# A two-layer streaming encoder step in split fp32: zero products at the opening, x in quarters, the sliding keys' unit first, the forget gates' logarithm later

## The chip, the cores and the metric

The kernel runs on one core of a Trainium2 chip. The metric is the device time of one execution in microseconds (us); three executions of the kernel before were timed and one more was profiled.

## What is computed

Two layers are applied to 320 rows (256 of a prompt, 64 of a sample with caches of 128 rows). All data are fp32. Cut to what matters here:

```
for l in range(DEPTH):                       # DEPTH = 2
    qa, ka, va, qb, kb, vb, lf, ga, gb = project_in(x, w_in[l], b_f[l])   # one product, split by columns
    # lf = log_sigmoid(fz + b_f): 8 forget gates per row
    qa, ka = rope(qa, pos), rope(ka, pos)
    oa = sliding-window attention(qa, ka, va, sink)       # branch A, 8 query heads on 2 key heads
    ob = forgetting attention(qb, kb, vb, cumsum(lf))     # branch B, 8 heads
    y  = merge_out(oa, ob, ga, gb, w_pa[l], w_pb[l], w_o[l])
    x  = layer_norm(ALPHA * x + y)
    x  = layer_norm(ALPHA * x + conv_ffn(x, w_gate[l], w_up[l], ..., w_down[l]))
```

## The kernel before, in words

Activations are held transposed: eight chunks of 128 features by 320 rows. Each fp32 value is split in two parts, `hi` (rounded for the fast product mode) and `lo` (the rest), and a product is the sum of three: hi by hi, lo by hi, hi by lo. ScalarE (ACT) makes `hi`, VectorE (DVE) subtracts to make `lo`, for the activations and for every weight.

The weights are cut into **units** of 128 output columns, numbered per layer in the order of `unit_list()`: 0 to 2 are the forget gates, the sliding keys (`ka`) and values (`va`); 3 to 6 `qa`, 7 to 10 `kb`, 11 is empty, 12 to 15 `vb`, 16 to 19 `qb`, then gates, output and feed-forward. A unit is 24 matmuls of 320 columns (8 chunks by 3; the forget unit needs 16). Four slots hold weights: SyncE's queue (SPq) loads unit u into slot u % 4, ACT casts it (`hi_part`, L972), DVE makes the rest (`lo_part`, L1226), and TensorE (PE) uses it. Each engine runs its own list in order, by the same loop over units; during unit u, ACT and DVE first prepare unit u + 3, then empty the bank of unit u, then do the steps that `SCHEDULE` hangs on u:

- `scores(p)` at unit 8 + 3p: PE multiplies queries and keys of pair p; DVE takes maxima; ACT exponentiates; `soften` on DVE normalises.
- `turn(p)` at 10 + 3p: PE transposes the probabilities into three spare banks, t0 and t2 are copied out by ACT (L1101, L1104), t1 by DVE (L1480).
- `values(p)` at 12 + 3p.
- `logf` at 7: ACT computes Abs, Exp and Ln of the gates (the Ln needs another activation table), DVE the last subtraction; `logft` at 9 turns it for the store; `sums` make its running sums, wanted by `scores(4)` at unit 20.

Four of the eight banks are spare and rotate; `scores(1)` takes the banks of t0 and t1 of `turn(0)`, so PE waits for both copies. As unit 11 is empty, nothing stands on PE between `turn(0)`, at the end of unit 10, and `scores(1)`.

The opening: SPq loads an identity matrix, x in two halves (a prompt part and a sample part each) into `xin` (it lies in `gates`, the name in the rows), then the first three units' weights, twelve small inputs and unit 3. GpSimd (POOL) loads the rope tables and a 1,312 KB mask table (`const_b`) as soon as x is there. PE transposes x, 3 matmuls for each of 8 chunks (L746), through four banks, ACT and DVE copy and split them, and units 0 to 2 follow. The `TOP` steps (caches and parameters turned by PE) stand between unit 2 and unit 3.

Of the kernel before, what the change touches and what calls it, by code (L numbers as in the profile page):

```python
# [29 lines left out]
P = 128  # L30
# [42 lines left out]
F_LO = 32  # L73


def unit_list():

    units = [("forget", 0, KC), ("ka", 0, KC), ("va", 0, KC)]
# [69 lines left out]
at_unit(7, "logf", 0)  # L148
# [3 lines left out]
at_unit(9, "logft", 0)  # L152
# [11 lines left out]
for _k in range(4):  # L164
    at_unit(10 + 3 * _k, "sums", _k)
# [15 lines left out]
for _u in range(TOP, NU):  # L181
    for _s, _i in SCHEDULE.get(_u, []):
        if (_s, _i) == ("norm", 1):

            while len(USES) % 4 != 3:
                USES.append(None)
        if _s == "keys":
            USES += [("kv", t) for t in KEY_TILES]
            continue
        USES += [(k, _i) for k in {"logf": (), "rope": (), "sums": (), "root": (), "soften": (), "scores": ("s2", "s0", "s1"), "turn": ("t0", "t1", "t2"),  # L190
                                   "values": ("o",), "norm": ("mean", "square")}.get(_s, (_s,))]
# [49 lines left out]
def build(nc, A, O):  # L241
# [3 lines left out]
    with ExitStack() as ctx:  # L245
# [98 lines left out]
        id16 = cb[:, CB_ID:CB_ID + P]  # L344

# [5 lines left out]
        x_in = [sem("x_in0"), sem("x_in1")]  # L351
# [39 lines left out]
        set_once = sem("set_once")  # L391
# [65 lines left out]

        def spare(l, key):

            return bank[4 + USE[key] % 4], FIRST + n(l, USED[key], N_USES)  # L460
# [11 lines left out]
        def _(sp):  # L472

            sp.dma_start(cf[:, 0:CF_COS], A["const_f"][:, 0:CF_COS]).then_inc(matrices_in, 16)
            for half in range(2):
                cols = slice(half * DM // 2, (half + 1) * DM // 2)
                sp.dma_start(xin[:, 0:2, cols],
                             A["x_prompt"][0].rearrange("(t p) d -> p t d", p=P)[:, :, cols]).then_inc(x_in[half], 16)
                sp.dma_start(xin[0:TS, 2, cols], A["x_sample"][0][:, cols]).then_inc(x_in[half], 16)

            def columns(w, l, c0, width=P):
                return w[l].rearrange("(c p) e -> p c e", p=P)[:, :, c0:c0 + width]

# [23 lines left out]
            for l in range(DEPTH):  # L507
                for u in range(NU):
# [13 lines left out]
                    kind, i, c = UNITS[u]  # L522
                    slot = u % SLOTS


                    sp.wait_ge(lo_made, unit_n(l, u + 1))
                    flat = raw[:, slot, :]
                    dst = flat.rearrange("p (c e) -> p c e", e=P)
                    if kind == "qa":

                        for g in range(2):
                            sp.dma_start(dst[:, :, g * HD:(g + 1) * HD],
                                         columns(A["w_in"], l, C_QA + (i + 4 * g) * HD, HD)).then_inc(landed[slot], 16)
                    elif kind == "pab":
                        wa = A["w_pa"][l].rearrange("(g t p) e -> g p t e", g=2, p=HD)
                        for g in range(2):
                            sp.dma_start(dst[g * HD:(g + 1) * HD, 0:4, :],
                                         wa[g, :, :, i * P:(i + 1) * P]).then_inc(landed[slot], 16)
                        sp.dma_start(dst[:, 4:8, :], columns(A["w_pb"], l, i * P)).then_inc(landed[slot], 16)
                    elif kind == "down":  # L540
                        k0, k1 = DOWN_CHUNKS[c]
                        sp.dma_start(dst[:, 0:k1 - k0, :],
                                     columns(A["w_down"], l, i * P)[:, k0:k1, :]).then_inc(landed[slot], 16)
                    else:
                        w, c0 = {"ka": ("w_in", C_KA), "va": ("w_in", C_VA), "kb": ("w_in", C_KB),
                                 "vb": ("w_in", C_VB), "qb": ("w_in", C_QB), "ga": ("w_in", C_GA), "forget": ("w_in", C_F),
                                 "gb": ("w_in", C_GB), "wo": ("w_o", 0), "gate": ("w_gate", 0),
                                 "up": ("w_up", 0)}[kind]
                        sp.dma_start(dst, columns(A[w], l, c0 + i * P)).then_inc(landed[slot], 16)
# [23 lines left out]
        def _(pool):  # L573
# [4 lines left out]
            pool.wait_ge(x_in[1], 32)  # L578
            pool.dma_start(cf[:, CF_COS:CF_ALL], A["const_f"][:, CF_COS:CF_ALL]).then_inc(tables_in, 16)
# [64 lines left out]
        def _(pe):  # L644
# [15 lines left out]
            def claim_tile(l, tile):  # L660
# [5 lines left out]
                elif at >= 4:  # L666
                    pe.wait_ge(*tile_released(l, TILES[at - 4]))
                return tile_bank(l, tile)
# [34 lines left out]
            def unit(l, u):  # L703
# [5 lines left out]
                fresh = {("forget", 0): (x_split, lambda k: n(l, k + 1, 2 * KC)),  # L709
                         ("pab", 0): (o_split, lambda k: n(l, k + 1, PAIRS) + 1),  # L710
# [38 lines left out]
            def step(l, kind, i):  # L749
# [56 lines left out]
                elif kind == "shift":  # L806

                    pe.wait_ge(r_ready, n(l, KC * i + 1, 2 * KC))
                    b = claim(l, ("shift", i))
# [103 lines left out]
            pe.wait_ge(matrices_in, 16)  # L913
            for o in range(KC):
                if o % (KC // 2) == 0:
                    pe.wait_ge(x_in[2 * o // KC], 32)
                if o >= 4:
                    pe.wait_ge(x_copied[o % 2], o // 2 - 1)
# [705 lines left out]
```

## Time and profile before

| | |
|---|---|
| time, median of 3 runs | 956.37 us (956.13 to 960.84) |
| the profiled execution's own time | 958.38 us |
| its span, first to last instruction | 956.6 us |
| PE busy | 925.4 us (97%) |
| DVE / ACT busy | 597.8 us (62%) / 497.5 us (52%) |
| mean granted TensorE clock | 0.990 |
| moved by DMA | 133.97 MB |

PE is busy nearly all the time, so the end moves with anything that lengthens or shortens PE's own list or its waits. The busy time of matmuls overlaps: the distance from start to start is what a product costs.

### The profile page before, as it was taken

The numbers are of one execution on the slowest core, as the hardware profiler recorded it, in microseconds if no ns is written. First come the engines' busy times: TensorE is split into PE (matmuls) and PEld (weight loads), VectorE is DVE, ScalarE is ACT, GpSimd is POOL, SyncE is SP. The second block draws the span as 40 slices with busy tenths as digits, with TensorE's granted clock in tenths as the row PEclk, the third lists the DMA queues.
The fourth block names the chain that finished last, engine by engine and source line by source line (L and its number), as shares of the span: only waits on it lengthen the run. The fifth ranks groups of instructions, "written<-read, shape, count | busy, mean of one in ns | idle before, by whom it ended". The sixth has DMA issues, their size and how long they took to land.

```text
span 956.6 us, 16348 instructions
## 1 busy us (share of the span) xinstructions
PE 925.4 (97%) x6470; PEld 895.9 (94%) x6470; DVE 597.8 (62%) x1210; ACT 497.5 (52%) x945; POOL 27.8 (3%) x43
## 2 busy tenths in 40 slices
PE   7999999999999999999989999999989999999994
PEld 5989999998999999999989999899989999999994
DVE  4775654578876666545487664448777666655444
ACT  4864554435855556533388545445467555554220
POOL 2000000000000000000000000000000000000002
PEclk9999999999999999999999999999999999999998
DMA  9745434454365455445734453345527455456421
GB/s 265 187 130 143 111 89 132 136 151 133 105 179 162 138 155 152 142 143 157 171 85 127 119 164 104 95 133 155 145 58 223 135 155 154 143 151 192 141 80 56
DMA packets 258053, 133.97 MB, mean 140 GB/s; under 512 B 22486, under 2 KB 254938, under 8 KB 257850
## 3 DMA queue, kind: packets, MB, share of 16 engines
q1 hardware_dynamic: 256218, 127.84, 47.8%
q0 software_dynamic: 1760, 5.09, 1.5%
q8 instruction: 52, 0.85, 0.4%
q14 instruction: 23, 0.19, 0.1%
HBM read 128.47 MB, written 4.57 MB: 139 GB/s over the span
## 4 chain that ended last, share of the span: by engine, by line
PE 96%; DVE 2%; ACT 1%; DMA 0%; issue 0%; SPq 0%; DVEq 0%
PE bank L676 28%; PE bank L677 27%; PE bank L678 27%; PE bank L746 3%; PE bank L908 2%; PE bank L692 1%; PE bank L698 1%; PE bank L695 1%; PE bank L867 1%; PE bank L863 1%; PE bank L860 1%; DVE roped_b L1504 1%; PE bank L882 1%; DVE raw L1268 0%; DMA gates<-in_x_sample 0%; ACT probs L1089 0%
## 5 line engine op out<-in xcount | busy, mean ns | idle before, releaser
L676 PE MATMUL bank<-act_hi,w_hi 128*128 128x320 f32 x1312 | 411.7, 314 | 0.0
L677 PE MATMUL bank<-act_lo,w_hi 128*128 128x320 f32 x1312 | 405.6, 309 | 0.0
L678 PE MATMUL bank<-act_hi,w_lo 128*128 128x320 f32 x1312 | 405.4, 309 | 0.0
L1226 DVE TENSOR_TENSOR w_lo<-raw,w_hi 128x1024 fp32r<-128x1024 f32 (+1 forms) x236 | 283.9, 1204 | 110.2 <-ACT w_hi L972 109.8
L972 ACT CAST w_hi<-raw 128x1024 fp32r<-128x1024 f32 (+1 forms) x236 | 244.2, 1035 | 162.2 <-PE bank L678 154.5
L676 PEld LDWEIGHTS bank<-act_hi,w_hi 128*128 128x128 f32 x1312 | 246.5, 188 | 2.7 <-DVE w_lo L1226 0.3
L677 PEld LDWEIGHTS bank<-act_lo,w_hi 128*128 128x128 f32 x1312 | 246.6, 188 | 0.2
L678 PEld LDWEIGHTS bank<-act_hi,w_lo 128*128 128x128 f32 x1312 | 246.5, 188 | 0.0
L676 PE MATMUL bank<-h_hi,w_hi 128*128 128x320 f32 x352 | 109.7, 312 | 0.0
L678 PE MATMUL bank<-h_hi,w_lo 128*128 128x320 f32 x352 | 108.8, 309 | 0.0
L677 PE MATMUL bank<-h_lo,w_hi 128*128 128x320 f32 x352 | 108.8, 309 | 0.0
L1303 DVE COPY tails<-a_ext 128x2 f32<-128x2 f32 x88 | 10.5, 165 | 90.3 <-ACT conv L1022 90.3
L676 PEld LDWEIGHTS bank<-h_hi,w_hi 128*128 128x128 f32 x352 | 66.1, 188 | 0.1
L677 PEld LDWEIGHTS bank<-h_lo,w_hi 128*128 128x128 f32 x352 | 66.1, 188 | 0.1
L678 PEld LDWEIGHTS bank<-h_hi,w_lo 128*128 128x128 f32 x352 | 66.1, 188 | 0.0
L1016 ACT COPY a_ext<-bank 128x256 f32<-128x256 f32 x44 | 16.4, 372 | 95.0 <-PE bank L678 89.8
L1089 ACT ACTIVATE probs<-bank,nmax 128x128 f32<-128x128 f32 (+2 forms) x80 | 32.5, 421 | 46.0 <-DVE nmax L1456 23.6
L1009 ACT ACTIVATE gates<-bank 128x320 f32<-128x320 f32 x32 | 14.2, 444 | 54.0 <-PE bank L678 54.0
L676 PE MATMUL bank<-o_hi,w_hi 128*128 128x320 f32 x128 | 39.6, 309 | 0.0
L677 PE MATMUL bank<-o_lo,w_hi 128*128 128x320 f32 x128 | 39.6, 309 | 0.0
L678 PE MATMUL bank<-o_hi,w_lo 128*128 128x320 f32 x128 | 39.6, 309 | 0.0
L1456 DVE TENSOR_REDUCE nmax<-bank 128x1 f32<-128x128 f32 (+2 forms) x80 | 22.6, 350 | 25.1 <-PE bank L882 25.1
(204 smaller groups left out, 971.4 us busy)
## 6 DMA issues: line engine op xcount, KB each, us to landing
raw<-in_w_in SPq DMA_DIRECT2D x62, 512.0 KB, 3.9
raw<-in_w_gate SPq DMA_DIRECT2D x44, 512.0 KB, 3.8
raw<-in_w_up SPq DMA_DIRECT2D x44, 512.0 KB, 4.3
raw<-in_w_down SPq DMA_DIRECT2D x32, 448.0 KB, 3.8
raw<-in_w_o SPq DMA_DIRECT2D x16, 512.0 KB, 3.9
raw<-in_w_down SPq DMA_DIRECT2D x16, 512.0 KB, 4.1
raw<-in_w_in SPq DMA_DIRECT2D x16, 256.0 KB, 5.5
raw<-in_w_pa SPq DMA_DIRECT2D x32, 128.0 KB, 2.9
```

Source lines behind the costliest of these rows:

```text
L676: pe.matmul(out, wh, hi[:, k0 + c, :], start=begin and c == 0, stop=False)
L677: pe.matmul(out, wh, lo[:, k0 + c, :], start=False, stop=False)
L678: mm = pe.matmul(out, wl, hi[:, k0 + c, :], start=False, stop=end and c == n_chunks - 1)
L746: return pe.transpose(out, src, id32[0:rows, 0:rows])
L908: mm = pe.matmul(b[rows, c0:c1], values_of(v, vc), probs_of(hd), start=start, stop=stop, skip_group_check=True)
L972: sc.copy(w_hi[:, slot, :, :].rearrange("p c e -> p (c e)")[:, 0:w], raw[:, slot, 0:w]).then_inc(hi_made, credit(u))
L1009: sc.activation(gates[:, i + (KC if kind == "gb" else 0), :], b[:, 0:TOK], ACT.Tanh, scale=0.5).then_inc(copied, 1)
L1016: sc.copy(e[:, 2:2 + TP], b[:, 0:TP])
L1089: ins = sc.activation(pr[:, at:at + w], src, ACT.Exp, bias=nmax[:, i, g:g + 1], accum_out=den[:, i, g:g + 1])
L1226: ve.tensor_tensor(w_lo[:, slot, :, :].rearrange("p c e -> p (c e)")[:, 0:w], raw[:, slot, 0:w], hi.bitcast(F32), ALU.subtract).then_inc(l ...
L1303: ve.tensor_copy(tails[:].rearrange("p (s r j) -> p s r j", s=2, r=2)[:, s, :, i], e[:, last:last + 2]).then_inc(tail_copied, 1)
L1456: ins = ve.tensor_reduce(nmax[:, i, g:g + 1], b[:, c0:c0 + w], AX.X, ALU.max, negate=True)
```

## The change

1. The opening. PE first does nine products of a zeroed tile `blank` (128x512, bf16), then transposes of x, three and two more zero products, and the products of unit 0 are interleaved chunk by chunk. x comes in quarters, its sample part by ACT's own DMA issues; the first weights go out right after the first quarter. The transposes rotate through six banks, and ACT and DVE split straight from the bank (the plain copy `xT` comes after). Units 0 and 1 are cast and split in halves. The mask table is issued only once the bank of `va` has been copied.
2. The order of units 0 to 2 becomes `ka`, `va`, `forget`.
3. In the second layer ACT prepares units 4 to 6 one unit earlier.
4. `logf` falls in two: ACT's part `logs` at unit 9 and DVE's `logf` at unit 10 (both were at 7); `logft` goes from 9 to 13, `sums` from 10, 13, 16, 19 to 12, 13, 15, 18.

```
-    units = [("forget", 0, KC), ("ka", 0, KC), ("va", 0, KC)]
+    units = [("ka", 0, KC), ("va", 0, KC), ("forget", 0, KC)]
...
-at_unit(7, "logf", 0)
+at_unit(9, "logs", 0)
+at_unit(10, "logf", 0)
...
-at_unit(9, "logft", 0)
+at_unit(13, "logft", 0)
...
-    at_unit(10 + 3 * _k, "sums", _k)
+    at_unit((12, 13, 15, 18)[_k], "sums", _k)
...
+        blank = cb[:, 0:512]
...
+            sp.dma_start(cf[:, 0:CF_MEAN], A["const_f"][:, 0:CF_MEAN]).then_inc(matrices_in, 16)
+            prompt_in(0)
+            weights_in(0, 0)
+            for q in range(1, QUARTERS):
+                prompt_in(q)
...
-            pool.wait_ge(x_in[1], 32)
-            pool.dma_start(cf[:, CF_COS:CF_ALL], A["const_f"][:, CF_COS:CF_ALL]).then_inc(tables_in, 16)
+            pool.wait_ge(x_in[QUARTERS - 1], 32)
+            pool.dma_start(cf[:, CF_MEAN:CF_ALL], A["const_f"][:, CF_MEAN:CF_ALL]).then_inc(tables_in, 16)
+            pool.wait_ge(copied, COPIED[("va", 0)])
             pool.dma_start(cb_wide, A["const_b"]).then_inc(masks_in, 16)
...
+            def turn_x(o):
+
+                if o % TILES_IN == 0:
+                    pe.wait_ge(x_in[o // TILES_IN], 32)
+                if o >= X_BANKS:
+                    pe.wait_ge(x_split, o - X_BANKS + 1)
+                    pe.wait_ge(x_copied[o % 2], (o - X_BANKS) // 2 + 1)
                 for t in range(3):
...
+            def keep_warm(count):
+
+                for k in range(count):
+                    pe.matmul(bank[1][:], blank[:, 0:P], blank[:], start=True, stop=True)
...
+            pe.wait_ge(blank_set, 1)
+            keep_warm(WARM_UP)
+            pe.wait_ge(matrices_in, 16)
+            turn_x(0)
+            turn_x(1)
+            keep_warm(3)
+            by_hi(0, 0)
+            by_hi(0, 1)
+            turn_x(2)
+            turn_x(3)
+            by_lo(0, 0)
+            by_lo(0, 1)
+            keep_warm(2)
+            turn_x(4)
+            turn_x(5)
+            for c in (2, 3):
+                by_hi(0, c)
+                by_lo(0, c)
+            turn_x(6)
+            turn_x(7)
...
+                    elif l > 0 and u < GROUP:
+
+                        hi_part(l, u + AHEAD + 1)
...
+            for q in range(QUARTERS):
+                cols = slice(q * DM // QUARTERS, (q + 1) * DM // QUARTERS)
+                act.dma_start(xin[0:TS, 2, cols], A["x_sample"][0][:, cols]).then_inc(x_in[q], 16)
...
+            ve.memset(blank, 0.0).then_inc(blank_set, 1)
```

What the change moves, first on ACT at units 7 to 10 of either layer. Before, the three functions of the gates (on `fe`, with their table load) stand between the copies of units 7 and 8 (`kT`), ahead of the exponentials (`probs,den`) of `scores(0)`:

```order
L994 COPY kT<-bank 128x320
L1075 ACTIVATE fe<-fz 8x320
L1076 ACTIVATE fe<-fe 8x320
L1077 ACT_TABLE_LOAD
L1077 ACTIVATE fe<-fe 8x320
L994 COPY kT<-bank 128x320
L1089 ACT_TABLE_LOAD
L1089 ACTIVATE probs,den<-bank,nmax 128x128
```

In the change, from the last instruction of `scores(0)` on:

```order
L1163 ACTIVATE sink_e<-sink_e 128x5
L1041 CAST w_hi<-raw 128x1024
L1063 COPY kT<-bank 128x320
L1144 ACTIVATE fe<-fz 8x320
L1145 ACTIVATE fe<-fe 8x320
L1146 ACT_TABLE_LOAD
L1146 ACTIVATE fe<-fe 8x320
L1041 CAST w_hi<-raw 128x1024
L1063 COPY kT<-bank 128x320
L1170 COPY probs_t<-bank 128x384
L1173 COPY probs_t<-bank 96x256
```

The four instructions on `fe` now stand behind `scores(0)`, ahead of the cast for unit 13, of the copy of unit 10 and of the copies t0 and t2 of `turn(0)`.

On DVE the same place, before, from the last operation of `soften(0)` to the copy t1 of `turn(0)`:

```order
L1473 TENSOR_SCALAR probs<-probs,rden 128x192
L1226 TENSOR_TENSOR w_lo<-raw,w_hi 128x1024
L1430 COPY logf_t<-bank 128x16
L1431 COPY logf_t<-bank 64x8
L1226 TENSOR_TENSOR w_lo<-raw,w_hi 128x1024
L1480 COPY probs_t<-bank 128x384
```

and in the change:

```order
L1569 TENSOR_SCALAR probs<-probs,rden 128x192
L1322 TENSOR_TENSOR w_lo<-raw,w_hi 128x1024 x2
L1499 SCALAR_TENSOR_TENSOR logf<-fz,fe 8x320
L1576 COPY probs_t<-bank 128x384
```

The copies of `logf_t` have gone to unit 13, and the subtraction for `logf`, once ahead of `scores(0)`, stands between the second `w_lo` (unit 13's) and the copy t1.

On PE the opening; before, it starts on the transposes of x and does all of them ahead of any product (the first of each kind):

```order
L746 MATMUL bank<-cf,gates 128x128 x2
L746 MATMUL bank<-cf,gates 128x64
```

and in the change:

```order
L949 MATMUL bank<-cb 128x512 x9
L766 MATMUL bank<-cf,gates 128x128 x2
L766 MATMUL bank<-cf,gates 128x64
L766 MATMUL bank<-cf,gates 128x128 x2
L766 MATMUL bank<-cf,gates 128x64
L949 MATMUL bank<-cb 128x512 x3
L956 MATMUL bank<-act_hi,w_hi 128x320
L957 MATMUL bank<-act_lo,w_hi 128x320
L956 MATMUL bank<-act_hi,w_hi 128x320
L957 MATMUL bank<-act_lo,w_hi 128x320
```

`cb` is here the zeroed tile; two chunks are transposed, and the first products of unit 0 (`ka`) follow before chunk 2.

## Rows read from the trace of the kernel before

**Rows 1.** Page: the chain that ended last, by engine.

```profile
PE 96%; DVE 2%; ACT 1%; DMA 0%; issue 0%; SPq 0%; DVEq 0%
```

**Rows 2.** Waits of PE, whole run: us in total, times, longest.

```profile
PE bank L860 <- ACT probs_t L1104: 1.0, 2, 0.5
```

**Rows 3.** Windows: length, busy (x count) by engine, PEclk, DMA share, GB/s.

```profile
0.00:9.05 9.05, 2.88 (x10) 1.58 (x11) 2.24 (x8) 2.45 (x5) 0.20 (x4) 1.00 0.72 210
13.60:19.10 5.50, 4.97 (x19) 4.97 (x20) 3.73 (x6) 2.99 (x5) 0.32 (x1) 1.00 1.07 350
```

**Rows 4.** Timeline of PE, opening: start, us, what.

```profile
6.17 7.35 PE L746 MATMUL bank<-cf,gates 128*128 128x128 f32 x24 [6.17 <-DMA gates<-in_x_sample]
...
19.72 0.31 PE L676 MATMUL bank<-act_hi,w_hi 128*128 128x320 f32 x1
19.86 0.31 PE L677 MATMUL bank<-act_lo,w_hi 128*128 128x320 f32 x1
...
25.88 0.71 PE L746 MATMUL bank<-cf,kcache 128*128 128x128 f32 x5
...
27.28 0.41 PE L676 MATMUL bank<-act_hi,w_hi 128*128 128x320 f32 x1
```

**Rows 5.** DMA issues at 2.86, 15.19 and 10.11 us: size, us to landing.

```profile
gates<-in_x_sample SPq DMA_DIRECT2D x1, 128.0 KB, 6.2
raw<-in_w_in SPq DMA_DIRECT2D x1, 256.0 KB, 7.0
kv<-in_const_b POOLq DMA_DIRECT2D x1, 1312.0 KB, 8.6
```

**Rows 6.** Timeline of ACT and DVE, opening: the parts of unit 3's weights.

```profile
22.26 1.05 ACT L972 CAST w_hi<-raw 128x1024 fp32r<-128x1024 f32 x1 [5.67 <-DMA raw<-in_w_in]
...
23.34 1.22 DVE L1226 TENSOR_TENSOR w_lo<-raw,w_hi 128x1024 fp32r<-128x1024 f32 x1 [5.30 <-ACT w_hi L972]
```

**Rows 7.** Timeline of ACT, layer 0, units 7 to 10.

```profile
45.83 0.47 ACT L1075 ACTIVATE fe<-fz 8x320 f32<-8x320 f32 x1
...
46.81 1.28 ACT L1077 ACT_TABLE_LOAD   x1
48.11 0.47 ACT L1077 ACTIVATE fe<-fe 8x320 f32<-8x320 f32 x1
...
52.47 0.37 ACT L1089 ACTIVATE probs<-bank,nmax 128x128 f32<-128x128 f32 x1 [1.72 <-DVE sink_e L1462]
...
55.50 0.45 ACT L994 COPY kT<-bank 128x320 f32<-128x320 f32 x1
55.82 1.08 ACT L972 CAST w_hi<-raw 128x1024 fp32r<-128x1024 f32 x1
58.44 0.43 ACT L994 COPY kT<-bank 128x320 f32<-128x320 f32 x1 [1.54 <-PE bank L678]
```

**Rows 8.** Timeline of DVE, layer 0, units 9 and 10.

```profile
57.67 1.21 DVE L1226 TENSOR_TENSOR w_lo<-raw,w_hi 128x1024 fp32r<-128x1024 f32 x1
59.09 0.56 DVE L1480 COPY probs_t<-bank 128x384 f32<-128x384 f32 x1 [0.22 <-PE bank L746]
```

**Rows 9.** Timeline of PE, layer 0: `logft`, `turn(0)` and the start of `scores(1)`.

```profile
54.41 0.28 PE L747 MATMUL bank<-cf,logf 8*64 8x8 f32 x2
58.24 1.03 PE L746 MATMUL bank<-cf,probs 128*128 128x128 f32 x8
59.80 0.49 PE L860 MATMUL bank<-kT,qT 64*128 64x128 f32 x4 [0.53 <-ACT probs_t L1104]
```

**Rows 10.** First norm of layer 0: timeline of PE, and one window.

```profile
235.05 1.47 PE L746 MATMUL bank<-cf,kT 128*128 128x128 f32 x12
237.82 0.55 PE L746 MATMUL bank<-cf,kT 128*128 128x128 f32 x3 [1.30 <-ACT kv L1069]
240.03 0.39 PE L692 MATMUL bank<-act_hi,w_hi 128*128 128x320 f32 x1 [1.66 <-ACT act_hi L1130]
240.00:260.00 20.00, 19.96 (x124) 19.77 (x125) 15.44 (x38) 16.57 (x32) 2.36 (x4) 0.91 0.30 95
```

More of the change, by code:

```diff
@@ L189 @@
             continue
-        USES += [(k, _i) for k in {"logf": (), "rope": (), "sums": (), "root": (), "soften": (), "scores": ("s2", "s0", "s1"), "turn": ("t0", "t1", "t2"),
+        USES += [(k, _i) for k in {"logs": (), "logf": (), "rope": (), "sums": (), "root": (), "soften": (), "scores": ("s2", "s0", "s1"), "turn": ("t0", "t1", "t2"),
                                    "values": ("o",), "norm": ("mean", "square")}.get(_s, (_s,))]
@@ L521, in _ @@
                         continue
[L522 to L549, printed above, removed]
+                    if l + u > 0:
+                        weights_in(l, u)
             def y_store(t, half):
@@ new lines, in by_lo @@
+            def by_lo(u, c):
+                pe.wait_ge(half_lo, 2 * u + 1 + c // (KC // 2))
+                mm = pe.matmul(bank[u][:, 0:TOK], w_lo[:, u, c, :], act_hi[:, c, :], start=False, stop=c == KC - 1)
+                if c == KC - 1:
+                    mm.then_inc(unit_used, 1)
+            pe.wait_ge(blank_set, 1)
[5 more added lines that the diff above has]
+            by_hi(0, 0)
@@ new lines, in _ @@
+            by_hi(0, 1)
[11 more added lines that the diff above has]
+            turn_x(7)
+            for c in range(4, KC):
+                by_hi(0, c)
+                by_lo(0, c)
+            for c in range(KC):
+                by_hi(1, c)
+            for c in range(KC):
+                by_lo(1, c)
@@ L929, in _ @@
                 else:
-                    for u in range(GROUP):
-                        unit(l, u)
+                    unit(l, 2)
                     for kind, i in SCHEDULE[TOP]:
@@ L1071, in step @@
             def step(l, kind, i):
-                if kind == "logf":
+                if kind == "logs":
                     act.wait_ge(z_ready, n(l, 1, 1))
@@ L1573, in _, with lo_halves @@
-            for u in range(1, SLOTS):
+            ve.memset(w_hi[:, AT[("forget", 0)], :, :].bitcast(F32), 0.0).then_inc(set_once, 1)
+            def lo_halves(u):
+                for part in range(2):
+                    cols = slice(part * KC * P // 2, (part + 1) * KC * P // 2)
+                    dve.wait_ge(half_hi, 2 * u + part + 1)
+                    ve.tensor_tensor(w_lo[:, u, :, :].rearrange("p c e -> p (c e)")[:, cols], raw[:, u, cols],
+                                     w_hi[:, u, :, :].rearrange("p c e -> p (c e)")[:, cols].bitcast(F32),
+                                     ALU.subtract).then_inc(half_lo, 1)
+                dve.wait_ge(half_lo, 2 * (u + 1))
+                dve.sem_inc(lo_made, 1)
@@ new lines, in x_lo, with x_plain @@
+            def x_lo(o):
+                dve.wait_ge(x_hi_made, o + 1)
+                ve.tensor_tensor(act_lo[:, o, :], x_bank(o), act_hi[:, o, :].bitcast(F32),
+                                 ALU.subtract).then_inc(x_split, 1)
+            def x_plain(o):
+                ve.tensor_copy(xT[:, o, :], x_bank(o)).then_inc(x_copied[0], 1)
+            x_lo(0)
+            x_lo(1)
+            lo_halves(0)
+            x_plain(0)
+            for o in range(2, KC):
+                x_lo(o)
+            lo_halves(1)
@@ L1574, in _ @@
+            for o in range(2, KC, 2):
+                x_plain(o)
+            for copied_by in x_copied:
+                dve.wait_ge(copied_by, KC // 2)
+            dve.sem_inc(var_ready, 2)
+            for u in range(2, SLOTS):
                 lo_part(0, u)
```

117 lines of the change are left out of this document (76 added, 41 removed).

## The prediction

> **What bounds the kernel now.** I read the page first: the chain that ended last is PE for 96% [rows 1]. So the question is where PE waits or runs slowly, and which of those places the change touches. The waits of PE show one inside the attention, twice in the run, 0.5 us each: `scores(1)` of either layer [rows 2]. The windows and timeline of the opening show the rest. PE starts at 6.17 us, when the sample part of the first half of x is there. It spends 7.35 us on 24 transposes, 0.31 us each [rows 4]; the same kind of transpose costs 0.12 us in the first norm (12 in 1.47 us) [rows 10]. The 19 products that follow start 4.97 / 19 = 0.26 us apart, the next ones 0.145 us [rows 3, 4]. 320 columns in 0.26 us are the 1.2 GHz level and 0.145 us is the 2.4 GHz one. The granted clock reads 1.00 in both stretches, so here the spacing tells more than that column. Unit 3, the first that the change leaves alone, starts at 27.28 us [rows 4]; what comes after is a chain of PE work in either kernel, and a gain at 27.28 reaches the end unless something takes it back.
>
> **The opening, PE's side.** By 9.05 us 210 GB/s times 9.05 us = 1,900 KB (here 1 KB is 1,000 bytes) have moved, and the last quarter of x stands behind the identity matrix (66 KB), x (1,311 KB) and unit 0's weights (524 KB): 1,900 KB. So I expect the last quarter at 9 to 10 us, as late as x is now (its last part lands at 2.86 + 6.2 = 9.06 [rows 5]). I take 9.7. The gain is that by then six of eight chunks are turned, their products are under way, and no four-bank rotation is in the way. The last two chunks take 6 x 0.12 = 0.7 us, their copy and subtraction 1 to 2 us, and unit 0 ends near 12.6. `va` is 24 x 0.145 = 3.5 us, with some waiting for its weights 16.2; `forget` 16 x 0.145 = 2.3: 18.5; the steps at `TOP` cost 27.28 - 25.88 = 1.4 [rows 4]: PE wants unit 3 at about 20.0.
>
> This takes the 2.4 GHz level from about 12 us on. The zero products start once the tile is set, in the second microsecond, and their 9 x 512 columns are 3.8 us at 1.2 GHz, over by about the time that the first quarter is there; the later five cost 1 to 2 us, mostly while PE waits for the splits. No row of before shows the clock under zero products. If they do nothing and the level rises at 19.1 as now, 24 of `va` and 16 of `forget` run at up to 0.26: some 3 us more, and PE wants unit 3 near 22.8.
>
> **The opening, the weights' side.** The cast of unit 3's weights starts at 22.26 after ACT has waited 5.67 us for the DMA, and the second part ends at 23.34 + 1.22 = 24.56 [rows 6]. The DMA engines are full in this stretch (share 1.07, 350 GB/s [rows 3]) and 1,312 KB of it are the mask table, issued at 10.11 and landed at 18.7 [rows 5]. The change holds the table back: 1,343 KB / 350 GB/s = 3.8 us at most; I take 3.5, so unit 3 lands near 18.7 and is split by 21.1. The later of the two sides is this one: unit 3 at 21.2, a gain of 27.28 - 21.2 = **6.1 us**. Bounds: 2.7 us if the split is ready at 24.56 as now (the issue queue, not the bytes, sets it; its second half was issued at 15.19 and took 7.0 [rows 5]), 7.3 us if PE's side alone counts. The table now lands among units 5 to 7; PE wants them 6 us earlier too, so they have little slack, but the bytes moved by then are the same. The table itself would be there near 23.5 + 8.6 + 2.4 (its cast to bf16) = 34.5; PE's first use, `scores(0)`, is at about 43.
>
> The sample part of x goes out on ACT's queue. The Trainium skill ("DMA: Bandwidth & Descriptors", Issuing engines are not separate DMA queues) says that this saves issue time and no bandwidth. By that, the parts of the first quarter come together earlier only because they are issued earlier and are smaller; the row [rows 5] of the small part that landed last agrees, and the term above counts no bandwidth for it.
>
> **The logarithm of the gates.** What goes from ahead of `scores(0)` frees nothing: ACT waits there 1.72 us for DVE's maxima [rows 7], which wait for PE. Where it comes to, it costs. On the clock of before, layer 0: ACT's copy of unit 9 is followed at 55.82 by the cast of unit 13 [rows 7]. Now Abs, Exp, table load and Ln come first, 48.11 + 0.47 - 45.83 = 2.75 us, and the cast runs from 58.5 to 59.6. DVE's `w_lo` of unit 13 (57.67 before [rows 8]) waits for it: 59.6 + 1.21 = 60.8; then `logf`, 0.45 by the 8x320 rows of ACT; then the copy t1, 0.56: 61.75. PE takes it up 0.15 us later, as before (59.09 + 0.56 = 59.65, then 59.80 [rows 8, 9]): `scores(1)` at 61.9. `logft` is gone from unit 9 (0.49 us, ending at 54.69 [rows 9]), so `turn(0)` ends at 58.24 - 0.49 + 1.03 = 58.8. PE stands for 3.1 us where it stood for 0.53. `logft` comes back at unit 13 at the same price. Cost: 2.55 us a layer, **5.1 us** in all. Nothing hides it, because unit 11 is empty. Bounds: nothing, if DVE's order there matters less than it looks; 2.75 + 1.28 = 4.0 a layer, 8 in all, if the whole block and the second table load show. On the price of the switch page and row differ. The table load took 1.28 us and Ln began at 48.11, right behind it [rows 7]. The Trainium skill ("ScalarE: Activation LUTs", What ACT_TABLE_LOAD costs) adds 1.38 us of draining to each switch: by the page the block would be 4.1 us, the total 2 x 1.4 = 2.8 us higher (an estimate from that page). The row decides.
>
> **The clock at that wait.** In the norm PE has, from 235.05 on, only transposes and idle stretches of 1.30 and 1.66 us; it resumes at 240.03, and the granted clock of the next 20 us is 0.91 [rows 10]: 0.09 x 20 / 0.5 = 3.6 us at the 1.2 GHz level. At 0.26 instead of 0.145 a product, 44% of that is lost: 1.6 us. The new stretch, transposes, 3.1 us idle, then small products, is much like it, and at its present 0.53 us the clock stays up. I count one fall in the two layers, **1.6 us**; bounds none and both, 3.2.
>
> **Other edits.** The earlier casts in layer 1 feed units behind the group of three, which holds PE far longer than a cast takes, and PE does not wait there now: 0. The new places of `sums` end at unit 18, ahead of `scores(4)` at 20: 0; `logft`'s copies on DVE have unit 14 as cover.
>
> **The sum.** -6.1 + 5.1 + 1.6 = +0.6 us on the profiled execution's own 958.38, which is 2.0 above the median: 956.37 + 0.6 = 957.0. Its own range is 953.5 to 960. What a measurement of this kernel tells from no change is about 0.5%, 4.8 us.
>
> **Rivals.**
> - The logarithm's move costs nothing (under 1 us in all), because something ahead of `turn(0)` is earlier than in my replay. For it: the engines have slack on average. Against: both lists are in order, and rows 7 and 8 leave 1.5 us, not 2.75. Time: 956.37 - 6.1 = 950.3.
> - The opening is bound by the issue queue and gives 2.7: 956.37 - 2.7 + 5.1 + 1.6 = 960.4.
> - The zero products do not raise the clock (the change doesn't do what its opening is for): the opening gives 27.28 - 22.8 = 4.5, and the sum is 956.37 - 4.5 + 5.1 + 1.6 = 958.6.
> - Slower: the wait at `scores(1)` is as long as the whole block, 4.0 a layer, and the clock falls each time (3.2): 956.37 - 6.1 + 8 + 3.2 = 961.5. It decides from a wait of 4.5 us on; ACT's copy t0, which I have near 60.3, would have to be the last, behind a table load.
>
> **How the numbers follow.** The forecast 0.60, then the rivals 0.14, 0.09, 0.10, 0.07 in this order. Faster by over 0.5% (under 951.6) holds most of the first rival and a corner of the forecast: 0.17. Slower (over 961.2) holds the last and a corner of the second: 0.09. The rest is 0.74. The range reaches from just under the first rival's upper part to the edge of the second: 951.0 to 960.6.
>
> **What would show it.** In the changed profile: PE's spacing 0.145 already in unit 0 (0.26 kills the clock's part); unit 3's first product near 21 (24.5 kills the weights' part); `scores(1)` with an idle stretch of 3 us behind DVE's copy t1 or ACT's in each layer (under 1 us kills the largest doubt, and the kernel is then faster); a clock of 0.50 in a stretch behind it in one or both layers. The prediction is wrong if the opening gives more than 8 us, or if the wait at `scores(1)` does not appear.

## The result, and the profile after

The changed kernel takes **965.04 us** (median of 7 executions, 962.99 to 965.82) where the kernel before took 957.7 (7 executions, 956.13 to 960.84; the three known at the time of the prediction are among them). The ratio is 1.0073 [1.0056, 1.009]: slower by 0.7%, and outside the forecast range of 951.0 to 960.6. The profiled execution took 965.04, its span is 963.2 (956.6 before).

The waits of PE in the changed kernel (line waited for: us in total, times, longest):

```profile
PE bank L881 <- DVE probs_t L1576: 7.2, 2, 4.1
PE bank L713 <- ACT act_hi L1199: 5.9, 3, 2.6
PE bank L766 <- ACT kv L1138: 2.6, 2, 1.3
```

The first row is `scores(1)`, which was 1.0 in all [rows 2] and is 7.2 now: 4.1 in layer 0 and 3.1 in layer 1. The wait of 6.2 us for the sample part of x [rows 4] is gone. The other two rows, the waits in the norms, are as they were.

The opening on PE's timeline (start, us, what):

```profile
1.56 4.02 PE L949 MATMUL bank<-cb 128*128 128x512 bf16 x9 [1.56 <-DVE cb L1647]
...
5.38 1.29 PE L766 MATMUL bank<-cf,gates 128*128 128x128 f32 x6
6.60 0.82 PE L949 MATMUL bank<-cb 128*128 128x512 bf16 x3
7.96 0.39 PE L956 MATMUL bank<-act_hi,w_hi 128*128 128x320 f32 x1 [0.55 <-ACT w_hi L1246]
8.19 0.31 PE L957 MATMUL bank<-act_lo,w_hi 128*128 128x320 f32 x1
8.34 0.31 PE L956 MATMUL bank<-act_hi,w_hi 128*128 128x320 f32 x1
...
21.43 0.71 PE L766 MATMUL bank<-cf,kcache 128*128 128x128 f32 x5
...
22.83 0.41 PE L697 MATMUL bank<-act_hi,w_hi 128*128 128x320 f32 x1
```

Nine zero products start about 0.42 us apart; the later three take 0.82 in all, and the fp32 products of unit 0 are 0.145 apart from 8.2 us on, a spacing that was reached only behind 19.1 us before [rows 3, 4]. The zero products do raise the clock, from the 1.2 GHz level to the 2.4 GHz one. Unit 3 starts at 22.83 instead of 27.28: 4.45 us are won here.

Layer 0 where the logarithm stands now, first ACT, then DVE, then PE:

```profile
53.42 1.28 ACT L1146 ACT_TABLE_LOAD   x1
54.72 0.47 ACT L1146 ACTIVATE fe<-fe 8x320 f32<-8x320 f32 x1
55.09 1.03 ACT L1041 CAST w_hi<-raw 128x1024 fp32r<-128x1024 f32 x1
```

```profile
56.15 1.23 DVE L1322 TENSOR_TENSOR w_lo<-raw,w_hi 128x1024 fp32r<-128x1024 f32 x1 [1.95 <-ACT w_hi L1041]
57.29 0.47 DVE L1499 SCALAR_TENSOR_TENSOR logf<-fz,fe 8x320 f32<-8x320 f32 x1
57.70 0.54 DVE L1576 COPY probs_t<-bank 128x384 f32<-128x384 f32 x1
```

```profile
53.28 1.03 PE L766 MATMUL bank<-cf,probs 128*128 128x128 f32 x8
58.38 0.80 PE L881 MATMUL bank<-kT,qT 64*128 64x128 f32 x4 [4.07 <-DVE probs_t L1576]
...
62.48 0.47 PE L698 MATMUL bank<-act_lo,w_hi 128*128 128x320 f32 x1
62.75 0.47 PE L699 MATMUL bank<-act_hi,w_lo 128*128 128x320 f32 x1
```

Read it backwards: `scores(1)` waits for DVE's copy t1, which stands behind `logf` and `w_lo`; `w_lo` waited 1.95 us for ACT's cast; the cast stands behind table load and Ln. After the wait the products are 0.27 us apart: 1.2 GHz, a granted clock of 0.50. This document calls such a stretch a fall. The windows of PE alone behind the wait (length, busy, granted clock, DMA share, GB/s), layer 0, then layer 1:

```profile
56.00:58.00 2.00, 0.00 (x0) 0.71 0.71 211
58.00:60.00 2.00, 1.62 (x10) 0.50 0.73 189
...
62.00:64.00 2.00, 2.00 (x10) 0.59 0.29 83
```

```profile
530.00:532.00 2.00, 2.00 (x10) 0.50 0.98 260
...
534.00:536.00 2.00, 2.00 (x14) 0.83 0.04 8
```

**The ledger.** It compares when PE starts the same step in the two traces. The rows of the kernel before, then of the changed kernel: `values(0)` of layer 0, `scores(1)` and `values(0)` of layer 1.

```profile
65.08 0.99 PE L908 MATMUL bank<-probs_t,kv 128*64 128x128 f32 x16
...
525.61 0.49 PE L860 MATMUL bank<-kT,qT 64*128 64x128 f32 x4 [0.52 <-ACT probs_t L1104]
...
530.89 0.99 PE L908 MATMUL bank<-probs_t,kv 128*64 128x128 f32 x16
```

```profile
66.04 0.99 PE L929 MATMUL bank<-probs_t,kv 128*64 128x128 f32 x16
...
528.63 0.80 PE L881 MATMUL bank<-kT,qT 64*128 64x128 f32 x4 [3.10 <-DVE probs_t L1576]
...
536.65 0.99 PE L929 MATMUL bank<-probs_t,kv 128*64 128x128 f32 x16
```

The changed kernel's start less that of before: unit 3 -4.45; `scores(1)` of layer 0 at 58.38 against 59.80 [rows 9], so -1.42; `values(0)` of layer 0 +0.96; `scores(0)` of layer 1 +1.06; `scores(1)` +3.02; `values(0)` +5.76; end +6.6. The wait of layer 0 took 3.0 (net of `logft`, which left that place), its slow stretch 2.4, the wait of layer 1 2.0, its slow stretch 2.7, and the two `logft` at their new place 0.6 each. That is 11.2; the stretches with the norms give 0.2 back, and 4.45 were won.

### The profile page after: what moved, and what is told of

Same layout as the page of the kernel before. It is cut to its first block, busy times and chain, and to the rows that moved or that the text cites. A ratio compares the mean times of both kernels' runs of the same rounds, so it can differ in the third digit from the quotient of the medians.

```text
span 963.2 us, 16405 instructions
## 1 busy us (share of the span) xinstructions
PE 930.6 (97%) x6484; PEld 898.3 (93%) x6484; DVE 598.8 (62%) x1213; ACT 497.9 (52%) x947; POOL 27.8 (3%) x43
## 4 chain that ended last, share of the span: by engine, by line
PE 89%; DVE 3%; ACT 3%; SPq 2%; DMA 1%; issue 1%; DVEq 0%
PE bank L697 26%; PE bank L698 26%; PE bank L699 26%; PE bank L929 2%; PE bank L766 2%; PE bank L713 1%; DMA raw<-in_w_in 1%; PE bank L719 1%; PE bank L716 1%; ACT w_hi L1041 1%; PE bank L888 1%; PE bank L884 1%; ACT probs L1158 1%; PE bank L881 1%; SPq L530 1%
## 5 line engine op out<-in xcount | busy, mean ns | idle before, releaser
L1399 DVE COPY tails<-a_ext 128x2 f32<-128x2 f32 x88 | 10.4, 164 | 90.2 <-ACT conv L1091 90.2
```

What stands on the lines that cost most here:

```text
L1399: ve.tensor_copy(tails[:].rearrange("p (s r j) -> p s r j", s=2, r=2)[:, s, :, i], e[:, last:last + 2]).then_inc(tail_copied, 1)
```

## The experiments

Theory A: the logarithm's new place costs about 10 us, as in this ledger, and the opening is worth its 4 us. The rivals put part of the loss elsewhere. Four kernels ran first, beside 17 executions of the kernel before, median 956.86 (mean 957.6).

**1. The logarithm back, the rest changed.**

```
-at_unit(9, "logs", 0) ... at_unit(10, "logf", 0)
+at_unit(7, "logs", 0) ... at_unit(7, "logf", 0)
-at_unit(13, "logft", 0)
+at_unit(9, "logft", 0)
-    at_unit((12, 13, 15, 18)[_k], "sums", _k)
+    at_unit(10 + 3 * _k, "sums", _k)
```

> The changed kernel with its opening, its unit order and its earlier casts in layer 1, but the logarithm, its transposes and the running sums at their old units (7, 9, 10, 13, 16, 19). Theory A (all of the loss is the logarithm's place, the opening is a pure gain of 4.45 us): no wait over 0.6 us at scores(1), clock 0.990, time 957.7 - 4.4 = 953.3 us (952 to 955). Theory B (the late mask table and the late units 5 and 6, not the logarithm, hold ACT and DVE back at scores(1)): a wait of 2 us or more stays in layer 0 alone, time 956 to 959.

Measured 960.92 (6 executions, 957.79 to 961.49), ratio 1.004 [1.0025, 1.0055]. The miss is 7.6 us: with the new opening alone the kernel was slower than before, in this handful (experiment 6 repeats it). The profiled execution was the fastest of the six, 957.79, so it can't explain their median; it shows one thing that went wrong. `scores(1)` waits 0.5 in both layers, which is what theory A wanted and theory B did not, but the opening has lost its clock. ACT, PE, and PE's windows:

```profile
8.38 1.14 ACT L1246 CAST w_hi<-raw 128x512 fp32r<-128x512 f32 x2 [1.36 <-DMA raw<-in_w_in]
```

```profile
9.14 0.60 PE L956 MATMUL bank<-act_hi,w_hi 128*128 128x320 f32 x1 [1.83 <-ACT w_hi L1246]
9.54 0.47 PE L957 MATMUL bank<-act_lo,w_hi 128*128 128x320 f32 x1
9.81 0.47 PE L956 MATMUL bank<-act_hi,w_hi 128*128 128x320 f32 x1
```

```profile
8.00:9.00 1.00, 0.00 (x0) 0.92 1.13 337
9.00:10.00 1.00, 0.86 (x3) 0.50 1.18 296
...
18.00:19.00 1.00, 1.00 (x5) 0.50 1.24 227
19.00:20.00 1.00, 1.00 (x8) 0.96 1.32 223
```

Unit 0's weights were cast 1.2 us later than in the profile of the changed kernel (at 8.38, behind a wait for the DMA, against 7.20 without one). PE stood for 1.83 us instead of 0.55, and the clock won by the zero products was gone till 19 us, when the kernel before has it too. The steps at `TOP` start at 26.74, 0.9 later than before, and stay 0.9 late through the attention of layer 0.

**2. The move of the logarithm alone, in the kernel before** (the edit of 1 the other way round, on the kernel before).

> The kernel before with nothing but the logarithm, its transposes and the running sums at the new units. Theory A: a wait of 3.1 us at scores(1) in both layers, the granted clock at 0.50 behind each for over 3 us, cost 2.55 + 2.4 us a layer, time 957.7 + 10 = 967.7 us (966 to 969). Theory B: layer 0 waits under 1 us, because here the weights of units 5 and 6 are not late against PE, and only layer 1 pays: about 962.5 us.

Measured 967.28 (4 executions, 966.8 to 967.87), ratio 1.0107 [1.009, 1.0123]: +10.4 on the medians, +9.7 on the means. The wait is there twice, 3.1 each, with no new opening around it:

```profile
PE bank L861 <- DVE probs_t L1481: 6.2, 2, 3.1
```

Read as a ledger against the kernel before, `scores(1)` is 1.96 later for the wait in either layer, `logft` costs 0.57 each, and the stretch from `scores(1)` to `values(0)`, 5.28 us long before, takes 6.83 and 7.99: falls that cost 1.55 and 2.71. That is 3.92 + 1.14 + 4.26 = 9.3 us. This part of theory A is confirmed.

**3. The wait at `scores(1)` filled with work.**

```
+                if p == 1:
+                    pe.wait_ge(copied, n(l, COPIED[("kb", 0)], N_COPIED))
+                    for _ in range(14):
+                        pe.matmul(bank[TILE[("vb", 0)] % 4][:], id16, cb[:, 0:512], start=True, stop=True)
```

> The changed kernel with 14 products of 512 columns (identity by mask table, results dropped in a bank that is free) in front of scores(1), in the time in which PE stands there. It tells the price of the clock from the price of the stall. If the fall of the clock costs 2.4 us a layer beside the stall, the clock stays at 1.00 there, PE still reaches scores(1) at the same time, and the time is 965.0 - 4.9 = 960.1 us (959 to 962). If the slow products after the wait have another cause, or what they lose is hidden, the time is 964 to 966 us, or more if the added products take longer than the wait.

Measured 963.87 (965.94, 966.92, 961.81, 960.31), ratio 1.007 [1.0043, 1.0096]. The times do not decide: two lie at 966 to 967, two at 960 to 962, as expected. In the profiled execution (965.94) the clock of the opening had fallen as in experiment 1, until 23 us, and `TOP` starts at 28.70. Behind the filled waits the same trace is clear: `scores(1)` to `values(0)` takes 5.28 us in layer 0 (64.57 to 69.85) and 5.27 in layer 1, as in the kernel before, where the changed kernel took 7.66 and 8.02. Both slow stretches are gone, the waits' 1.96 each is still there. The time was measured again in a steadier kernel (11 and 12).

**4. The logarithm behind `turn(0)`** (`logs` at unit 10 behind the transposes of the probabilities, `logf` at 12).

> The changed kernel with ACT's part of the logarithm behind the copies of turn(0) at unit 10, and DVE's part at unit 12. Theory A says that what costs is the order on ACT ahead of the cast of unit 13 and of the copies, not how late the logarithm is: no wait over 0.6 us at scores(1), exponentials of scores(1) about 1.3 us later but hidden behind units 12 and 13, time 953.3 us (952 to 955). A rival, that the second table load near the scores costs by itself, gives a new wait at turn(1) of 1 us or more a layer: 956 to 958 us.

Measured 961.14 (12 executions, 957.13 to 963.2), ratio 1.0033 [1.0018, 1.0049]. Neither the 953.3 of theory A nor the rival's 956 to 958. `scores(1)` waits only 0.7 now, and what is late next is `logft`, behind which the clock fell too (0.83 in the window from 60 to 80 us). ACT, DVE and PE:

```profile
PE bank L881 <- DVE probs_t L1576: 1.4, 2, 0.7
```

```profile
58.19 0.47 ACT L1146 ACTIVATE fe<-fe 8x320 f32<-8x320 f32 x1
```

```profile
68.04 0.47 DVE L1499 SCALAR_TENSOR_TENSOR logf<-fz,fe 8x320 f32<-8x320 f32 x1
```

```profile
68.56 0.38 PE L766 MATMUL bank<-cf,logf 8*128 8x8 f32 x2 [2.18 <-DVE logf L1499]
```

ACT has the logarithm ready 9.4 us before DVE subtracts: here it is not ACT's block that PE waits for, but DVE's step at unit 12, with `logft` only one unit behind it. So theory A was right about `scores(1)`, and the place as it was built is not free. `logft` could be hung later, as only the store needs it; that was not tried.

After these four the cost of the logarithm's place was clear and that of the opening was not. Theory C: in most executions the opening loses its clock in the wait for unit 0's weights, and nothing else is wrong with it. Rival D: something in its order costs, whatever the clock does, above all the mask table, which now comes late. Four kernels ran together, beside 35 executions of the kernel before, median 958.92 (mean 958.2). That kernel has two humps: 15 of the 35 lie between 955.1 and 957.2, 20 between 958.5 and 961.2. Means are given beside medians for this reason.

**5. No zero products**, logarithm back (`range(count)` of `keep_warm` to `range(0)`).

> The changed kernel with the logarithm's place of before, and with none of the zero products (the nine at the start and the three and two between the transposes). Theory C (the new opening is only worth what its clock is worth, and the clock raised by the zero products is lost again in the wait for the sliding keys' weights in most executions): without zero products the clock is at 1.2 GHz up to about 19 us as it was in the kernel before, and the time is that of the kernel with zero products whose clock fell, 958 to 961 us; the opening then brings nothing against the kernel before. Rival D (the order of the opening costs time of its own, whatever the clock): 962 us or more. Rival E (the zero products still bring their part): 964 us.

Measured 959.67 (10 executions; five from 954.94 to 957.29, five from 962.05 to 963.71; mean 959.2), ratio 1.0013 [0.9988, 1.0037]. In the profile the work at `TOP` starts at 26.49, where it starts at 25.88 before [rows 4], and PE stays 0.6 late through the attention: without its clock the new order wins nothing. The two groups come, as far as the clock tells, from the norms and not from the opening: the five fast executions have a mean granted clock of 0.992 or 0.993, the five slow ones 0.984, and the profile, a slow one (962.32), reads 0.83 in the windows of all three norms from 240, 480 and 700 us, where the kernel before reads 0.91.

**6. The kernel of experiment 1 again.**

> The kernel of the first experiment once more, for the spread of its opening: theory C expects most executions near 960 to 961.5 us with a clock of 0.982 to 0.985, and any execution whose weights land in time near 953 us with a clock of 0.990 or more; rival D expects no execution under 957 us.

Measured 957.58 (10 executions, 954.77 to 961.07; mean 957.9), ratio 0.9991 [0.9971, 1.0011]. So experiment 1 had drawn a bad handful: this kernel is not slower than before, and not measurably faster. Neither forecast holds: two of the ten lie at 960 to 961.5, where theory C expected most, and five lie under 957, where rival D expected none. In the profiled execution, the slowest (961.07), the opening kept its clock (1.00 throughout, `TOP` at 21.61). What happened to its lead, ACT, then DVE and PE:

```profile
30.39 1.05 ACT L1041 CAST w_hi<-raw 128x1024 fp32r<-128x1024 f32 x1 [3.37 <-DMA raw<-in_w_in]
```

```profile
47.00 0.48 DVE L1499 SCALAR_TENSOR_TENSOR logf<-fz,fe 8x320 f32<-8x320 f32 x1 [1.67 <-ACT fe L1146]
```

```profile
54.62 1.09 PE L766 MATMUL bank<-cf,probs 128*128 128x128 f32 x8 [0.38 <-DVE probs L1569]
57.60 0.69 PE L881 MATMUL bank<-kT,qT 64*128 64x128 f32 x4 [1.88 <-DVE probs_t L1576]
```

ACT waits for weights three times, 1.6, 2.1 and 3.4 us; then the logarithm at unit 7 comes to it late, DVE waits for it ahead of the maxima, and PE, which is early, stands at `turn(0)` and for 1.88 us at `scores(1)`. The clock fell behind that wait (0.94 and 0.97 in the windows from 40 and from 60 us). The wait is in layer 0 alone, as theory B of experiment 1 had it. Of 4.3 us of lead at `TOP`, 0.6 are left at `values(0)`; the norms, where this execution too reads 0.83 to 0.86, make the rest of its time.

**7. A longer bridge** (`keep_warm(3)` to `keep_warm(11)` ahead of unit 0, logarithm back).

> The changed kernel with the logarithm's place of before, and eleven zero products instead of three ahead of the first product of unit 0, so that TensorE has work for 1.7 us more while the sliding keys' weights land. Theory C: the wait ahead of the first product is under 0.5 us, the granted clock stays at 1.00 through the first 25 us, unit 3 begins near 23.3 us (4 us ahead of the kernel before), and the median is 952 to 954 us with the kernel before at 956.5 to 957. Rival D (the loss of the opening lies behind it, in the late tables and a ScalarE that falls behind, not in the clock): 958 to 961 us although the clock stays up.

Measured 957.51 (12 executions, 954.29 to 961.93; mean 957.7), ratio 0.9996 [0.9977, 1.0015]. The profile (956.89) has the clock at 1.00 to 26 us and `TOP` at 21.72, as theory C wanted, and the kernel is no faster: neither C's 952 to 954 nor D's 958 to 961. Theory C falls as the only cause.

**8. The bridge, and the mask table early.**

```
             pool.dma_start(cf[:, CF_MEAN:CF_ALL], ...).then_inc(tables_in, 16)
-            pool.wait_ge(copied, COPIED[("va", 0)])
             pool.dma_start(cb_wide, A["const_b"]).then_inc(masks_in, 16)
             pool.wait_ge(masks_in, 16)
+            pool.wait_ge(copied, COPIED[("va", 0)])
             nc.gpsimd.tensor_copy(cb[:], cb_wide).then_inc(masks_ready, 1)
```

> The kernel with eleven zero products, and besides the transfer of the mask table issued right behind the other tables as before (its cast still behind the first copies of the sliding values). Theory C: the masks are not on the path once the clock stays up, 952 to 954 us, the same as without this edit within 1 us. Rival D: the late mask table is what the opening costs, and this kernel is 3 us or more faster than the one with the late table.

Measured 954.39 (12 executions, 952.77 to 959.68; mean 955.6), ratio 0.9974 [0.9955, 0.9993]: 3.1 under experiment 7 by the medians, 2.0 by the means; the two intervals overlap, so the times alone do not show it. The traces do. The waits at `scores(1)` in 7, then in 8:

```profile
PE bank L881 <- DVE probs_t L1576: 1.9, 1, 1.9
```

```profile
PE bank L881 <- DVE probs_t L1576: 1.3, 2, 0.8
```

With the table early, ACT's longest wait for weights moves to 21.6 us (4.52, ahead of a unit that PE then takes up 0.61 us late), and at 27 and 29.6 it waits 0.94 and 0.45, where it waited 2.3 and 4.1 in experiment 7. The clock stays at 1.00 from 40 to 80 us, where 7 had 0.97 and 0.94.

PE's starts in the kernels with the logarithm at its old place, less those of the kernel before (25.88 at `TOP`, 65.08 at `values(0)` of layer 0):

| experiment | mask table | at `TOP` | at `values(0)` | lead lost between |
|---|---|---|---|---|
| 5 | late | +0.61 | +0.60 | 0 |
| 1 | late | +0.86 | +0.85 | 0 |
| 6 | late | -4.27 | -0.64 | 3.6 |
| 7 | late | -4.16 | +0.10 | 4.3 |
| 8 | early | -3.95 | -3.02 | 0.9 |
| 9 (below) | early | -3.06 | -1.61 | 1.5 |

This is one profile each. When PE has a lead and the table is late, nearly all of the lead is gone (1.5 us of it in a fall behind the wait in 6 and in 7); with the table early most or half of it stays. So rival D was right that the late table costs; that it costs 3 us or more of the median is not shown.

What was left was the spread of every kernel, 4 to 8 us, with a granted clock between 0.984 and 0.993. [rows 10] shows a clock fall in the first norm; the profile of the kernel before has one in each of the windows from 240, 480 and 700 us (0.91 each), those of experiments 1 and 7 have two, and the one from 700 us reads 1.00. The last four kernels take that away and put the questions of 3 and of the opening again. They ran beside 26 executions of the kernel before, median 958.91 (mean 958.2). All four have these fillers, bf16 products whose results nothing reads:

```
 (ahead of the claim of kv 5, i == 5)
+                        for _ in range(5):
+                            pe.matmul(bank[TILE[("gate", 0)] % 4][:], id16, cb[:, 0:512], start=True, stop=True)
 (in group)
+                if l + u0 > 0:
+                    for _ in range(7 if u0 else 11):
+                        pe.matmul(bank[TILE[UNITS[u0][:2]] % 4][:], id16, cb[:, 0:512], start=True, stop=True)
```

**9. The fillers on experiment 8.**

> The last kernel (eleven zero products, mask table early, logarithm at its old place), and in each layer's two norms bf16 products whose results nothing reads in the waits of TensorE: five ahead of the fourth keys' transpose, seven ahead of the gate group, eleven ahead of the first group of layer 1. Theory C: what spreads the runs of every kernel here over 4 to 8 us is the granted clock falling at none, some or all of these three waits (near 236, 478 and 702 us). With the waits filled the clock stays at 1.00 there, the runs lie within 1.5 us of each other, and the median is 949 to 952 us. Rival F (the spread comes from elsewhere, the fillers only push the products back): 954 to 957 us with the same spread.

Measured 952.72 (6 executions, 951.89 to 953.9), ratio 0.9946 [0.9928, 0.9964]. The range shrank from 6.9 us in experiment 8 to 2.0, but neither the 1.5 nor the 949 to 952 was reached. Here unit 0's weights were cast as late as 8.58, and the longer bridge did its work: PE idled 0.31 us ahead of them, and the clock stayed at 1.00.

**10. The fillers alone, on the kernel before.**

> The kernel before with only these fillers in the norms. Theory C: the two humps of the kernel before (near 956 and 960 us) become one at 952.5 to 955 us, and the distance from this kernel to the one with the new opening and the same fillers is the net worth of the opening once its clock holds and its mask table is early: 3 to 4.5 us. If the new opening is worth nothing even then, the distance is under 1 us.

Measured 954.54 (9 executions, 953.87 to 955.0), ratio 0.9963 [0.9949, 0.9977]. The 26 executions of the kernel before beside it lie between 955.51 and 961.16. Windows of experiment 10, which answer to the last row of [rows 10] and to the other two norms; every one has the clock at 1.00:

```profile
240.00:260.00 20.00, 20.00 (x136) 1.00 0.38 117
...
480.00:500.00 20.00, 19.77 (x132) 1.00 0.35 94
...
700.00:720.00 20.00, 19.72 (x128) 1.00 0.31 97
```

So the two humps are the clock at the three norm waits: filled, they vanish, and with them 4.4 us of the median. The opening, with its clock and its table mended, is worth 954.54 - 952.72 = **1.8 us**: more than nothing, less than the 3 expected. Between these two profiles the lead at `TOP` is 2.4 (22.82 against 25.21; in experiments 7 and 8, with the same bridge and earlier weights for unit 0, `TOP` was at 21.72 and 21.93), at `scores(0)` 1.8 (46.47 against 48.24, `w_lo` of unit 3 is 0.54 late), and at `scores(1)` 0.9 (58.19 against 59.12), since PE waits there 1.36 for DVE and not 0.52. It stays 0.9 from there on. Experiment 8, with the same front, kept 3.0 against the kernel before, so the worth of the opening differs from execution to execution.

**11. The late logarithm on 9** (the three edits of 1 reversed).

> The kernel with the norms filled, and the logarithm, its transposes and the sums at their places of the changed kernel. Theory A (two waits of 3.1 us instead of 0.5 at the second pair's scores, a clock fall behind each, and a little delay at the transposes): 10 us, within 1.5, above the kernel with the logarithm at its old place. Rival (part of the 10 us was the opening's or the norms' doing): under 7 us above it.

Measured 959.92 (12 executions, 958.4 to 961.16): 7.2 above experiment 9, under the 8.5 to 11.5 of theory A and just over the rival's 7.

**12. The same with the wait filled** (the edit of 3 on 11).

> The kernel with the late logarithm once more, with 14 bf16 products whose results nothing reads ahead of the second pair's scores in each layer, so that TensorE works while it waits. Theory A: the clock stays at 1.00 behind the two waits; the waits themselves (2.6 us each more than with the early logarithm) remain, so 5 to 6 us above the kernel with the early logarithm and 4 to 5 us under the one with the wait unfilled. Rival (the stretch of 1.2 GHz costs nothing, because DVE and ScalarE set the pace there): the same time as the unfilled one.

Measured 957.18 (12 executions; eleven from 956.84 to 957.45, one 962.66): 4.5 above experiment 9 and 2.7 under 11, where 5 to 6 and 4 to 5 were expected. Eleven of the twelve lie below every execution of 11, so the slow stretch does cost time. PE's timeline around `scores(1)`, in 11 and then in 12:

```profile
58.54 0.49 PE L887 MATMUL bank<-kT,qT 64*128 64x128 f32 x4 [3.10 <-DVE probs_t L1582]
```

```profile
55.43 3.19 PE L884 MATMUL bank<-cb 128*128 128x512 bf16 x14
58.69 0.49 PE L891 MATMUL bank<-kT,qT 64*128 64x128 f32 x4
```

and the window around the wait of layer 1, in 11 and then in 12:

```profile
520.00:540.00 20.00, 16.90 (x124) 0.91 0.49 132
```

```profile
520.00:540.00 20.00, 19.92 (x150) 1.00 0.49 134
```

`scores(1)` starts at the same time, within 0.15 us, whether PE idles or works; what the filler saves is the clock behind it. That parts the cost of the late logarithm: 4.5 us of waiting (with `logft`), and the rest clock. The 4.5 is on the low side, because experiment 9 waits 1.36 us for DVE in layer 0 already; against the kernel before, experiment 2 has 3.92 + 1.14 = 5.1.

The clock part is 2.7 by medians. A fall is not certain: the profile of 11 has waits of 3.10 us in both layers, and behind the one of layer 0 the clock stays up:

```profile
58.00:60.00 2.00, 1.46 (x13) 1.00 0.63 168
```

What was lost between `scores(1)` and `values(0)` against 5.28 us: behind a wait of 3.1 us nothing and 1.5 (11), 1.55 and 2.7 (2), 2.7 (changed kernel, layer 1); behind one of 4.07 us 2.4; behind one of 1.9 us 1.5 in 6 and in 7.

## Why the prediction was wrong, point by point

- **The logarithm's wait: right, and closely.** The replay put 3.1 us of idle time at `scores(1)` behind t1; layer 1 and experiment 2 show 3.10, by the very chain that was named (cast, `w_lo`, `logf`, t1). Two layers, with the return of `logft`, were priced at 5.1 and cost 5.1 in experiment 2. On the table load the trace went by its row again: 1.28 us and Ln right behind it, 54.72.
- **The clock at that wait: mechanism right, size wrong.** The step was "I count one fall in the two layers, **1.6 us**; bounds none and both, 3.2". It fell in both, and a fall was longer than the 3.6 us at the lower level taken from the norm: PE worked at the 0.27 spacing from 58.38 to about 63.6 and from 528.63 to about 534.6. In the changed kernel 2.4 and 2.7 us were lost by the ledger, 5.1 against 1.6, beyond the bound too. This is the largest error, 3.5 us. With a fall of nothing to 2.7 us behind the same wait, a row from another place could not give the size.
- **The opening: 4.45 at unit 3 instead of 6.1.** The step that failed is the later side. Unit 3's weights were split at 21.0, near the 21.1 of the weights' side; PE came at 22.83. PE's side had been put at 20.0 because unit 0 was to end near 12.6, soon after the last quarter of x. That quarter was there by 9.96, near the 9.7 forecast, but PE turned its chunks only at 12.62: from 7.96 on PE had no idle time, and its own list set the pace. Six transposes, priced at 0.7 us by the first norm's 0.12 each, took 1.1 to 1.2 each time. The products behind the last ones took till about 15.7, and `va`, `forget` and `TOP` then came at the durations forecast. This is 1.65 us.
- **What follows the opening: the step left out.** The prediction said that "a gain at 27.28 reaches the end unless something takes it back", and that the table's bytes moved to where units 5 to 7 have little slack, and then counted nothing for it. Held back, the table was issued at 23.64 and landed 6.6 us later; ACT waited 3.82 us for unit 6's weights, DVE was about a microsecond further behind PE at `scores(0)` than before, and the wait of layer 0 is 4.07 and not 3.10. With the logarithm in its old place and PE early the same lateness makes a wait of 1.9 at `scores(1)` (experiments 6 and 7). With the early table it is 0.8 in experiment 8 and 1.36 in 9: shorter, not gone. This is 1.0 us.
- **The opening's clock was taken as sure once the zero products worked.** In two of the five profiles of kernels with the changed kernel's own zero products (experiments 1 and 3) it fell again in the wait for unit 0's weights. Why these land in time or a microsecond late is not settled.
- **The rivals.** The slower one had the right sign; it asked for the whole block of 4.0 a layer and both falls. The falls came, the block did not. The rival by which zero products raise nothing is refuted by their spacing; that its gain for the opening, 4.5, is nearly the measured 4.45 is chance.
- **The sum.** Forecast -6.1 + 5.1 + 1.6 = +0.6; by the ledger -4.45, then 3.0 + 2.0 for the waits and 1.1 for `logft` at its new place (6.1 against 5.1), 5.1 for the clock and -0.2 in the norms: +6.6, as in the spans, 963.2 - 956.6. Another 1.3 of the miss is the level that the sum was put on: 956.37 was the median of three, over seven it is 957.7.
- **What does not add up.** By medians the move alone is 10.4 (experiment 2), the opening alone between +4.1 (1) and -1.3 (6), and both together 7.3. Part of the gap is likely that the costs overlap: with the opening alone DVE can be late at `scores(1)` already (1.9 us in 6 and in 7). The rest lies within what the two handfuls of the same kernel, 1 and 6, differ by.

What stays open: what decides whether the clock falls behind a wait of 3.1 us and for how long; and whether a place of the logarithm with DVE's step and `logft` further apart than in experiment 4, or no table switch, would be free of a wait. Neither was tried.

The best kernel of the study is experiment 9, 952.72, ratio 0.9946. Most of its gain, 4.4 us, comes from the fillers in the norms and not from the change; the opening adds 1.8.

## What to carry to other kernels

When a change makes PE wait 2 to 4 us, price the wait and the slow stretch behind it apart. In this kernel the stretch cost from nothing to 2.7 us, so it belongs in the range and not only into the sum; a run with the wait filled by products that nothing reads parts the two. A lead won at the start is only worth what the slowest helper can follow: look for the first place where ACT or DVE is the later one, and for the transfer that was pushed there. If a kernel's times come in two humps, look at the granted clock at its regular waits before judging any change by a few microseconds, and fill them first.

## What the runs showed of the hardware

- Zero bf16 products of 512 columns raise the clock: they start 0.42 us apart at first, and from about 5.4 us on the transposes behind them run at the upper level (6 in 1.29 us; in the kernel before 24 in 7.35 [rows 4]). The granted clock column reads 1.00 throughout, before and after the rise.
- A fall does not need a long wait, and a long wait does not always bring one. After 1.83 us of idle time at 7.3 to 9.1 us (experiment 1) the clock was down for 10 us of almost unbroken work; after 0.55 us (changed kernel) and 0.31 us (experiment 9) it stayed up; after 3.10 us in layer 0 of experiment 11 it stayed up too.
- Three idle places of about 3 us in 957, filled with 35 products whose results nothing reads (12 in each first norm, 11 ahead of layer 1), took 4.4 us off the median and the range from 5.7 us to 1.1.
